# Token-major gate values and a paired conv LayerNorm in a hybrid conv, gMLP and MoE block

### Which function is being tuned?

```python
def conv_module(z, w_dw, b_dw, ln_g, ln_b):
    a, g = jnp.split(z, 2, axis=-1)
    y = a * jax.nn.sigmoid(g)
    y = lax.conv_general_dilated(y, w_dw[:, None, :], ..., feature_group_count=CONV_WIDTH) + b_dw
    y = layer_norm(y.reshape(B, S, CONV_GROUPS, CONV_GROUP_DIM), ln_g, ln_b)   # 8 groups of 64
    return jax.nn.silu(y.reshape(B, S, CONV_WIDTH))

def chunked_sgu(z, ln_g, ln_b, w_s, b_s):
    u, v = jnp.split(jax.nn.gelu(z), 2, axis=-1)
    v = v.reshape(B, S // CHUNK, CHUNK, GMLP_HEADS, GMLP_HEAD_DIM)             # 8 heads of 64
    v = layer_norm(v, ln_g, ln_b)
    w = w_s * jnp.tril(jnp.ones((CHUNK, CHUNK)))
    mixed = jnp.einsum("hts,bcshd->bcthd", w, v) + b_s.T[None, None, :, :, None]
    return u * mixed.reshape(B, S, GMLP_WIDTH)

z = modulate(rms_norm(x, g_mix), sh1, sc1) @ w_in
mix = concat([conv_module(z_conv), chunked_sgu(z_sgu)]) @ w_out
x = x + gt1 * mix
```

### What was edited?

The four z tiles of v are made with tokens on the partitions (h as the stationary operand, the weights moving). Their LayerNorm then runs along the free dimension on VectorE: sums per head, centring, sums of squares, one small reciprocal, one multiplication per tile. Its scale and bias move behind the gate matmuls: the scale joins the bias add there, and the bias enters through the row sums of the gate weights. The LayerNorm of the convolution is done for two tiles together: a centring matmul, a variance of 2 x 32 rows in one bank, one root and one reciprocal per pair, and a matmul that spreads the rows over the groups. The gate bias rows and w_out are loaded ahead of the adaLN units 21 to 23. The gate matmuls go by gate tile instead of by chunk, each tile is signalled by itself, and the first projection group waits per tile. A few semaphores are merged. The core of the diff:

```diff
-            for n in range(KC, ROUNDS * KC):
+            for n in range(KC, 2 * KC + ADA_BUFS):
...
             sp.dma_start(wout_sb, wout_dram).then_inc(wout_in, 16)
+            for n in range(2 * KC + ADA_BUFS, ROUNDS * KC):
+                ada_unit(n)
...
+            def v_square(t):
+                act.wait_ge(v_centred, t + 1)
+                if t >= 2:
+                    act.wait_ge(v_var, t - 1)
+                act.activation(v_sq[:, t % 2, :], v_sb[:, t, :], ACT.Square).then_inc(v_squared, 1)
+
+            def ln_squares(pair):
+                for j in range(2):
+                    act.wait_ge(ln_centred, 2 * pair + j + 1)
+                    if pair:
+                        act.wait_ge(ln_normed, j + 1)
+                    act.activation(ln_sq[:, j, :], ps[:, 5 + j, :], ACT.Square).then_inc(ln_squared, 1)
+                    act.copy(ln_yc[:, j, :], ps[:, 5 + j, :]).then_inc(ln_copied, 1)
+
+            def ln_sqrt(pair):
+                act.wait_ge(ln_var, pair + 1)
+                act.activation(ln_root, ps[0:64, 7, :], ACT.Sqrt, bias=eps_col[0:64]).then_inc(ln_rooted, 1)
...
-                dst = v_t[:, n - 2 * CT, :] if n < 3 * CT else y_cat[:, n - 2 * CT, :]
+                dst = v_sb[:, n - 2 * CT, :] if n < 3 * CT else y_cat[:, n - 2 * CT, :]
                 act.activation(dst, ps[:, n % 4, :], ACT.Gelu_apprx_tanh).then_inc(gelu_ready, 1)
                 if n == 2 * CT + 2:
                     mod_cols(1, mod1, [(q, 0) for q in (2, 3)])
-                if n >= 10:
-                    ln_sqrt(n - 10)
-                if 10 <= n < 14:
-                    v_scale(n - 10)
-                if n >= 9:
-                    ln_square(n - 9)
                 if 9 <= n < 11:
                     act.wait_ge(gt1_spread, n - 8)
                     act.copy(gt1b[:, (n - 9) * HALF:(n - 8) * HALF], ps[:, 7, :]).then_inc(gt1_ready, 1)
-                if 11 <= n < 15:
-                    v_out(n - 11)
+                if 9 <= n < 13:
+                    v_square(n - 9)
+                if n == 11:
+                    ln_squares(0)
+                if n == 12:
+                    ln_sqrt(0)
+                    act.wait_ge(v_var, T)
+                    act.activation(v_stat[:, 1], v_stat[:, 1], ACT.Sqrt, bias=eps_col[:], scale=1.0 / HD
+                                   ).then_inc(v_rooted, 1)
                 if n == 15:
                     mod_cols(2, mod2[:], [(q, 1) for q in (0, 1)])
-            for n in range(6, 8):
-                ln_sqrt(n)
-                if n + 1 < 8:
-                    ln_square(n + 1)
+            ln_squares(1)
+            ln_sqrt(1)
...
+            def v_centre(t):
+                dve.wait_ge(gelu_ready, t + 1)
+                heads = v_sb[:, t, :].rearrange("p (h d) -> p h d", h=HEADS)
+                link(dve.reduce_sum(v_stat[:, 0, t, :], heads, AX_X))
+                dve.scalar_tensor_tensor(heads, v_stat[:, 0, t, :].unsqueeze(2).to_broadcast([P, HEADS, HD]),
+                                         -1.0 / HD, heads, ALU.mult, ALU.add).then_inc(v_centred, 1)
+
+            def v_variance(t):
+                dve.wait_ge(v_squared, t + 1)
+                dve.reduce_sum(v_stat[:, 1, t, :], v_sq[:, t % 2, :].rearrange("p (h d) -> p h d", h=HEADS), AX_X
+                               ).then_inc(v_var, 1)
+
+            def v_norm():
+                dve.wait_ge(v_rooted, 1)
+                link(dve.reciprocal(v_stat[:, 1], v_stat[:, 1]))
+                for t in range(T):
+                    heads = v_sb[:, t, :].rearrange("p (h d) -> p h d", h=HEADS)
+                    dve.tensor_tensor(heads, heads, v_stat[:, 1, t, :].unsqueeze(2).to_broadcast([P, HEADS, HD]),
+                                      ALU.mult).then_inc(v_ready, 1)
+
+            def sgu_biases():
+                dve.wait_ge(rowsum_done, 1)
+                dve.wait_ge(sgu_rows_in, 16 * HEADS)
+                for i in range(CT):
+                    last = dve.scalar_tensor_tensor(sgu_bias[:, i, :], ps[:, 5, i * P:(i + 1) * P],
+                                                    conv_c[:, i, TAPS + 4:TAPS + 5], sgu_b_row[:, i, :],
+                                                    ALU.mult, ALU.add)
+                last.then_inc(sgu_bias_ready, 1)
+
+            def ln_recip(pair):
+                dve.wait_ge(ln_rooted, pair + 1)
                 dve.reciprocal(ln_root, ln_root).then_inc(ln_rstd, 1)
-                dve.wait_ge(ln_rstd, n + 1)
-                dve.tensor_tensor(dst, ln_yc[:, n % 2, :], ln_root, ALU.mult).then_inc(ln_normed, 1)
+
+            def ln_norm(pair, j):
+                dve.wait_ge(ln_copied, 2 * pair + j + 1)
+                dve.wait_ge(ln_spread, 2 * pair + j + 1)
+                dve.tensor_tensor(y_cat[:, 2 * pair + j, :], ln_yc[:, j, :], ps[:, 4 if pair and j else 7, :], ALU.mult
+                                  ).then_inc(ln_normed, 1)
...
-            conv((2, 3), 0, TAPS_BY[0])
-
-            for n in range(CT + 2):
-                ln_centre(n)
-                conv((2, 3), TAPS_BY[n], TAPS_BY[n + 1])
-                if n == 5:
-                    mod_rows(2, mod2[:], 4)
-                ln_norm(n)
-            dve.wait_ge(conv_step, TAPS * CT)
-            ln_centre(CT + 2)
+            conv((2, 3), 0, 5)
+            sgu_biases()
+            v_centre(0)
+            conv((2, 3), 5, 10)
+            v_centre(1)
+            v_variance(0)
+            conv((2, 3), 10, 14)
+            v_centre(2)
+            v_variance(1)
+            conv((2, 3), 14, 18)
+            v_centre(3)
+            v_variance(2)
+            conv((2, 3), 18, 20)
+            v_variance(3)
+            conv((2, 3), 20, 24)
+            ln_recip(0)
+            v_norm()
+            conv((2, 3), 24, 26)
+            ln_norm(0, 0)
+            mod_rows(2, mod2[:], 4)
+            conv((2, 3), 26, 28)
+            ln_norm(0, 1)
+            conv((2, 3), 28, TAPS)
             for i in range(CT):
-                dve.wait_ge(sgu_mixed, 1)
-                dve.wait_ge(sgu_rows_in, 16 * HEADS)
+                dve.wait_ge(sgu_mixed, i + 1)
+                if i == 0:
+                    dve.wait_ge(sgu_bias_ready, 1)
                 bank = ps[:, i, :].rearrange("p (c n) -> p c n", c=T)
-                link(dve.tensor_tensor(bank, bank, sgu_b_row[:, i, :].unsqueeze(1).to_broadcast([P, T, P]),
-                                       ALU.add))
+                link(dve.scalar_tensor_tensor(bank, bank, conv_c[:, i, TAPS + 3:TAPS + 4],
+                                              sgu_bias[:, i, :].unsqueeze(1).to_broadcast([P, T, P]),
+                                              ALU.mult, ALU.add))
                 dve.tensor_tensor(y_cat[:, CT + i, :], ps[:, i, :], y_cat[:, CT + i, :], ALU.mult
                                   ).then_inc(sgu_out, 1)
-
-            ln_norm(CT + 2)
-            ln_centre(CT + 3)
-            ln_norm(CT + 3)
+            ln_recip(1)
+            for j in range(2):
+                ln_norm(1, j)
...
+                    if q == 3:
+                        last = pe.matmul(ps[:, bank, :], h_t[:, k, part], w[:, k, :],
+                                         start=(k == 0), stop=(k == KC - 1))
...
-            def ln_mean_of(n):
-
-                if n < CT:
-                    pe.wait_ge(gelu_ready, n + 1)
-                else:
-                    pe.wait_ge(conv_step, TAPS * CT if n >= CT + 2 else TAPS * 2)
-                if n >= 1:
-                    pe.wait_ge(ln_centred, n)
-                src = v_t[:, n, :] if n < CT else y_cat[:, n - CT, :]
-                pe.matmul(ps[:, 5, :], group_mean[:], src, start=True, stop=True).then_inc(ln_mean, 1)
-
-            def ln_var_of(n):
-                pe.wait_ge(ln_squared, n + 1)
-                if n >= 1:
-                    pe.wait_ge(ln_rooted, n)
-                pe.matmul(ps[:, 6, :], group_mean[:], ln_sq, start=True, stop=True).then_inc(ln_var, 1)
-
-            def turn_v(n):
-
-                pe.wait_ge(v_scaled, n + 1)
-                if n >= 1:
-                    pe.wait_ge(v_ready, n)
+            def ln_centre(pair):
+                pe.wait_ge(conv_step, TAPS * CT if pair else TAPS * 2)
+                if not pair:
+                    pe.wait_ge(sgu_bias_ready, 1)
+                for j in range(2):
+                    if pair:
+                        pe.wait_ge(ln_copied, j + 1)
+                    pe.matmul(ps[:, 5 + j, :], centre[:], y_cat[:, 2 * pair + j, :], start=True, stop=True
+                              ).then_inc(ln_centred, 1)
+
+            def ln_variance(pair):
+                pe.wait_ge(ln_squared, 2 * pair + 2)
+                if pair:
+                    pe.wait_ge(ln_normed, 2)
                 else:
                     pe.wait_ge(gt1_ready, 2)
-                for t in range(T):
-                    last = pe.transpose(ps[:, 7, t * P:(t + 1) * P], v_t[:, n, t * P:(t + 1) * P], ident[:])
```

(147 more changed lines are left out.)

28 lines of the change are left out of this document (1 added, 27 removed).

### What does the profiler show before the change?

One profiled execution on the slowest core, in us unless ns is written; L12 is line 12 of the kernel. 1 busy time (PEld: TensorE's weight loads), 2 busy tenths in 40 slices (PEclk: granted clock), 3 DMA queues, 4 the chain that ended last, 5 costly groups with the idle time before them and its releaser, 6 DMA issues. The chain is left out here.

```text
span 573.2 us, 7487 instructions
## 1 busy us (share of the span) xinstructions
PE 467.7 (82%) x2597; PEld 241.1 (42%) x2597; DVE 251.1 (44%) x466; ACT 173.1 (30%) x430; POOL 82.1 (14%) x101
## 2 busy tenths in 40 slices
PE   0869999999998599996279999368999997977800
PEld 0324334434444244555145555235555554554500
DVE  2122987887999924333702223102332222201137
ACT  5121000124464132222154333113344333233013
POOL 5000200000000000003212222202233322121100
PEclk9979999999999899996579999869999999889965
DMA  8999757005700998003329999999999999999365
GB/s 334 419 381 381 293 227 272 22 12 218 302 1 1 389 419 327 38 37 149 142 99 355 362 368 403 381 415 362 366 361 373 375 392 382 397 385 408 146 227 227
DMA packets 39388, 159.71 MB, mean 279 GB/s; under 512 B 7390, under 2 KB 8926, under 8 KB 28062
## 3 DMA queue, kind: packets, MB, share of 16 engines
q1 hardware_dynamic: 30688, 147.60, 66.9%
q0 software_dynamic: 5408, 8.43, 4.6%
q10 hardware_dynamic: 3230, 2.88, 1.5%
HBM read 154.94 MB, written 12.85 MB: 293 GB/s over the span
## 5 line engine op out<-in xcount | busy, mean ns | idle before, releaser
L1311 PE MATMUL ps<-ring,work 128*64 128x256 f32 x1056 | 131.9, 406 | 13.9 <-DMA ring<-in_w_up 10.1
L1136 PE MATMUL ps<-ring 128*128 128x512 f32 x256 | 113.9, 601 | 2.3 <-DMA ring<-in_w_in 2.3
L715 ACT ACTIVATE work<-ps,mod_col,a_col 128x64 f32<-128x64 f32 x264 | 81.7, 417 | 108.5 <-PE ps L1303 108.5
L1311 PEld LDWEIGHTS ps<-ring,work 128*64 128x64 f32 x1056 | 81.4, 146 | 52.3 <-issue 16.7
L814 DVE SCALAR_TENSOR_TENSOR work<-ring,conv_c,work 128x512 f32<-128x512 f32 x120 | 83.3, 746 | 1.2
L984 DVE TENSOR_TENSOR work<-work,ps 128x128 f32<-128x128 f32 x33 | 9.6, 289 | 154.2 <-ACT work L721 154.2
L1136 PEld LDWEIGHTS ps<-ring 128*128 128x128 f32 x256 | 48.8, 193 | 65.4 <-issue 61.8
L1323 PE MATMUL ps<-ring,work 128*64 128x512 f32 x264 | 63.4, 593 | 2.0 <-DVE work L988 1.2
L1215 PE MATMUL ps<-work 128*128 128x512 f32 x128 | 55.9, 593 | 1.0 <-DVE work L866 1.0
L515 POOL DMA_INDIRECT y_rows<-work x32 | 33.8, 1056 | 150.4 <-DVE work L993 143.3
L1087 PE MATMUL ps<-ring 128*32 128x512 f32 x192 | 25.4, 638 | 17.4 <-DMA ring<-in_w_ada 17.4
(11 more groups left out here) (166 smaller groups left out, 314.9 us busy)
## 6 DMA issues: line engine op xcount, KB each, us to landing
ring<-in_w_gate SPq DMA_DIRECT2D x32, 1024.0 KB, 20.6
ring<-in_w_up SPq DMA_DIRECT2D x32, 1024.0 KB, 24.2
ring<-in_w_down SPq DMA_DIRECT2D x32, 1024.0 KB, 23.0
ring<-in_w_ada SPq DMA_DIRECT2D x24, 1024.0 KB, 9.5
ring<-in_w_in SPq DMA_DIRECT2D x4, 2048.0 KB, 21.7
work<-in_w_out SPq DMA_DIRECT2D x1, 4096.0 KB, 14.3
ring<-y_rows SPq DMA_DIRECT2D x8, 512.0 KB, 7.3
x_sb<-in_x SPq DMA_DIRECT2D x4, 512.0 KB, 6.9
```

The lines of the kernel that those rows point to most:

```text
L715: last = act.activation(dst[:, k, :], ps[:, bank, k * SLOTS:(k + 1) * SLOTS], ACT.Identity, bias=mod_col[:, 0, k:k + 1], scale=a2_col[:, k ...
L1136: last = pe.matmul(ps[:, bank, :], w[:, k, cols * P:(cols + 1) * P], h_t[:, k, :], start=(k == 0), stop=(k == KC - 1))
L1311: last = pe.matmul(ps[SLOTS * j:SLOTS * (j + 1), bank, 0:2 * P].rearrange("p (g f) -> p g f", g=2), src[:, k, :], w[:, :, k, j * P:(j + 1) ...
```

### How fast was the old version?

| | |
|---|---|
| median of 3 runs | 580.77 us (577.73 to 581.26) |
| the profiled execution, its time | 574.93 us |
| its span | 573.2 us |
| PE busy | 467.7 us (82%) |
| DVE busy | 251.1 us (44%) |
| ACT busy | 173.1 us (30%) |
| granted clock, mean | 0.92 |
| HBM traffic | 293 GB/s over the span |

### What was predicted before the run?

Before the change, a chain through VectorE behind TensorE's last z tile was taken to bound the mixer. The projection starting 14 us earlier, less about 2.6 us more matmuls, gave about 11.5 us: 569.5 against 580.8, range 564 to 576.

### Faster or slower?

Change in run time: -2.6%.

| | before | after |
|---|---|---|
| median | 580.53 us (577.73 to 581.26) | 564.53 us (563.55 to 566.09) |
| the profiled execution, its time | 574.93 us | 563.55 us |
| its span | 573.2 us | 561.8 us |
| DVE busy | 251.1 us | 235.0 us |
| ACT busy | 173.1 us | 155.3 us |

The ratio is 0.9736, 95% interval 0.9696 to 0.9775: 15.3 us of 580.5, and 13 to 18 us by the interval. The two profiled executions differ by less, 11.4 us, because that of the kernel before was the quickest of its five (574.93 against 577.73 to 581.26).

The account below looks back on a forecast made before the run.

Parts of the forecast that it names:

- The stretch up to the last z tile: TensorE before the projection: near 11.5 us removed, other matmuls and a wait added; last z tile ends about 4 us earlier.
- The start of the projection: Output projection on TensorE: starts near 181.5 us as gate tiles come one by one, 14 us earlier than 195.5.
- VectorE's saved time: VectorE in the mixer: loses six reciprocals (20 us), gains some 10 us of work, ends taps near 174, then waits.
- The early load: Loads in the mixer: loading w_out earlier only clears the way, since it was not waited for; no gain given.
- what the projection carries: Output projection on TensorE: about 2.6 us more matmuls, one more variance and two spreads, leaving about 11.5 us of gain.
- the strongest way to the other side: TensorE granted half its clock over the 27 us projection, giving back more than 11.5 us: about 588 us; no separate chance.

### Why was the prediction right?

The forecast was 569.5 us (564 to 576), faster by over 1% with a chance of 0.79; measured were 564.53 us, inside the range near its lower end. The main cause of the gain is the one that it named: before the change TensorE had ended its last z tile at 179.75 us and the output projection could start only at 195.52, behind a chain over ScalarE and VectorE; now the projection starts at 183.24 with no gap on TensorE between the two. Below, "counted from z tile 8" means from the start of the first gate value tile, which began 1.5 us later in the profile after than in the one before, ahead of nearly all that was changed.

- **The stretch up to the last z tile.** The forecast was about 4 us less on TensorE, for LayerNorm matmuls and turns taken away and fewer put in. Counted from z tile 8 it was 3.4 us, and the wait of 1.5 us in front of the row sums was there (1.49). With that tile done twice (7.0 us more of TensorE) the projection started 6.9 us later: TensorE is the bound there now.
- **The start of the projection.** It was forecast at 181.5, 14 us earlier. Counted from z tile 8 it came 13.8 us earlier, at 183.24 in absolute time.
- **What carries it.** With only the gate values turned token-major (conv LayerNorm tile by tile, one wait for all gate tiles, w_out late) the projection starts 8.7 us earlier than before, of 13.8, counted from z tile 8. With only the signals and waits for single gate tiles undone (gate matmuls by chunk again) it starts 4.9 us later than in the changed kernel. What is left for the paired conv LayerNorm and the earlier w_out is 0.2 us at the projection, and 0.5 us at the first expert matmul; the medians (569.36 and 571.24 us, the kernel with less of the change being the faster) do not resolve it.
- **VectorE's saved time.** The forecast had VectorE through its taps near 174 and waiting for the gate matmuls; it was at 175.55, and waited 3.37 us. The terms of that sum were off: it took six reciprocals away (20 us), but ahead of the end of the taps there had been five full ones, and one of 3.34 us and one of 0.29 us are still there, so 13.1 us went. VectorE's waits for other engines in that stretch also fell, from 8.2 to 4.6 us, so that the sum came out is in part luck. The forecast did not count the 20 us as a gain of their own, and the runs bear that out. In the kernel before, six reciprocals cut from 512 columns to 16, with nothing else changed, gave 0.76% (2.2 to 6.6 us), since VectorE then waited for ScalarE and TensorE at steps that stood ahead of the gate tiles. Put into the changed kernel, 11.9 us of reciprocals cost 8.0 us: TensorE waited 6.07 us for the last taps, which had 5.9 us to spare before, and its centring matmuls behind that wait ran slower.
- **The early load.** "The earlier w_out load only clears the way: it was not waited for" holds for w_out, but the change moves the gate bias rows in the same step, and these are needed: with both loads late VectorE waited 27.95 us for the bias rows and the kernel took 592.10 us, slower than before. The prediction left that out.

The term that was mis-sized is what the projection carries. The prediction gave it about 2.6 us more matmuls, for one more variance and two spreads, and so cut 14 us to 11.5. From the start of the projection to the first turn behind it the kernel took 37.1 us before and 36.8 us after. A variance stood in there before too (1.12 us, behind a wait of 1.54 us); now both tiles' variance takes 1.05 us, both spreads together 1.13 us, and the wait is gone. So 1.1 us of matmuls came in and not 2.6, and they took the place of a wait. At the first turn behind the projection the kernel was 14.1 us ahead counted from z tile 8 (12.6 in absolute time), and not 11.5.

The rest of the difference to 564.5 is not a mechanism that a run showed. The profiled executions differ by 11.4 us and the medians by 16.0, since the kernel before spread more, and its profile was its quickest execution. The time from the first expert matmul to the end lay between 284.6 and 289.0 us in the traces of the kernels before and after and of all six variants, so 2 us more or less there has no cause that is known from here.

That the clock would be halved over the projection, the strongest way to the other side, did not happen (the 588 us given for it are 18.5 us over the forecast, less than the 27 us that full halving of a projection of 27 us would add): the granted clock was 1.00 from 180 to 220 us, and TensorE had no idle stretch ahead (before, with 6.8 us idle from 180 to 200, it was 0.91 there). In the run with late loads it fell to a mean of 0.74 in two windows of 20 us, and behind its three waits of 4.9 to 7.9 us matmuls cost 8.6 us more. Not every wait did this: behind one of 3.84 us, with the gate waits undone, the granted clock stayed at 1.00. The Trainium skill's page "TensorE: Matmul & The Clock Gate", part 1, "What's actually happening", says that the default state is throttled to 1.2 GHz and that activity releases it to 2.4 GHz. The traces agree: the lowered clock stands behind idle stretches of TensorE, and closing the gaps in front of the projection went with a granted clock of 1.00.

ScalarE got 18 us back as well (173.1 to 155.3 busy), much of it table loads: the per-tile roots between the gelus made 12 loads of 1283 ns between 100 and 205 us, where 4 are left, 10.3 us less. The page "ScalarE: Activation LUTs" of the Trainium skill, section "What ACT_TABLE_LOAD costs", gives about 1283 ns for one load as well; the trace agrees to the nanosecond.

### What carries over to other kernels?

When one engine ends a stage and the next stage waits for a chain over two others, ask of each link what stands in front of it in its own queue: here 19 us less of VectorE's time gave only about 4 us, while the whole change, with statistics that need no matmul and no turn on TensorE and a wait per tile in place of one for all, gave 13.8 at the start of the projection. A layout that adds a small operand to the middle of a stream also adds a load that is now urgent; move the load with it, or the stall of the consumer spreads to other engines, as in the run of 592.10 us. And measure how much the freed engine now has to spare before giving it more to do, towards each engine that waits for it: here 3.4 us towards its own next step and 5.9 us towards TensorE.

### What was not expected of the hardware?

In these runs a reciprocal's time on VectorE goes by its columns: 3.35 us for 128x512, 2.95 us for 128x448 (mean of four) and 0.25 us for 128x16, about 6.2 ns a column (3.35 less 0.25, over 496), where a multiplication of two 128x512 tiles takes 0.69 us in all. Half the partitions saved nothing: 64x512 took 3.34 us. So the root rows of two tiles, side by side on 2 x 32 partitions, cost what one tile costs.

The same pairing was cheap on TensorE. The two spreads of 32 rows each took 1.13 us issued back to back, and 1.12 us when one stood alone earlier in the same trace; the two variances of 32 columns took 1.05 us, and one full variance 1.12 us in the kernel before.

A wait of TensorE can cost more than its length: behind one of 6.07 us, in the run with four reciprocals added, the centring matmuls took 3.78 us in place of 1.98, and the granted clock had a mean of 0.58 in the 6 us from 188 us on, between its levels of 1.2 GHz (0.50) and 2.4 GHz (1.00):

```profile
188.00:194.00 6.00, 6.00 (x9) 2.40 (x8) 4.71 (x7) 3.43 (x5) 0.00 (x0) 0.58 1.02 418
```
